# Low halves of the recurrence's gate weights: the subtraction moved from VectorE to GpSimd

### What does this kernel compute?

```python
def branch_inputs(t):
    z, xbc, dt_raw, q, f, v, g = _split(t @ w_in, IN_SIZES)
    ...
def merge(s, y, o):
    ys = rms_norm(y * silu(s['z']), ssd_nw, SSD_GROUPS)
    os_ = rms_norm(o, hg_nw, HG_HEADS) * silu(s['g'])
    return concatenate([ys, os_]) @ w_out
```

### Which lines change?

In the outputs stage the subtraction leaves VectorE's list, where it stood one step behind ScalarE's cast, and enters GpSimd's. There it is placed between the totals: after each pair of totals, all subtractions follow whose cast stands at least two steps ahead of the step at which the next pair is wanted, and then the products with the gate by the same rule. The 23 subtractions themselves, their sizes and their semaphores stay. (`wanted_at` is passed by the GpSimd part of `gla_outputs`; `take_low` is shared with the stage ahead, which has it on GpSimd already.)

```diff
         self.high_at = {h: max(1, finished(stream.per_half * (h - stream.slots + 1)) + 1) for h in self.halves}
-        self.low_at = {h: at + 1 for h, at in self.high_at.items()}
...
-        self.multiplied = self.gated
+        self.multiplied, self.split = self.gated, self.first_half
...
     def pool(self, pool, wanted_at):
 
+        while self.split in self.halves and self.high_at[self.split] + 2 <= wanted_at:
+            self.take_low(pool, self.split)
+            self.split += 1
         while self.multiplied < DT and self.evict_at[self.multiplied] + 2 <= wanted_at:
             self.gate_y(pool, self.multiplied)
             self.multiplied += 1
 
     def dve(self, dve, i):
         stream = self.stream
-        for h, at in self.low_at.items():
-            if at == i:
-                self.take_low(dve, h)
```

### Where does the old version spend its time?

The page is one execution under the profiler, slowest core; times in us unless marked ns, Lnnn a source line. Parts: engine busy times, 40 slices in busy tenths (PEclk is TensorE's granted clock), DMA queues, the critical chain, the costliest instruction groups (busy, mean ns, idle before and its releaser), DMA issues. The chain is left out here.

```text
span 2761.7 us, 42190 instructions
## 1 busy us (share of the span) xinstructions
PE 2595.7 (94%) x16298; PEld 2035.2 (74%) x16298; DVE 1664.4 (60%) x2633; ACT 1112.8 (40%) x1881; POOL 188.0 (7%) x186
## 2 busy tenths in 40 slices
PE   6978999987989999999999999999899998999998
PEld 3743698865768788887664788878588766888887
DVE  3537512267776688744898798853763676544432
ACT  3433311155663465422534555522322254355521
POOL 0006600013222000000000000000000000000000
PEclk9989999999999999999999999999999999999999
DMA  8734412211114233241121233331431001233232
GB/s 315 242 102 143 149 54 61 68 37 40 40 49 132 61 99 97 77 136 47 48 59 32 69 107 98 91 116 53 129 91 46 3 17 35 88 94 96 84 114 69
DMA packets 382088, 241.00 MB, mean 87 GB/s; under 512 B 7792, under 2 KB 353776, under 8 KB 381936
## 3 DMA queue, kind: packets, MB, share of 16 engines
q1 hardware_dynamic: 381936, 238.89, 28.5%
HBM read 236.24 MB, written 2.10 MB: 86 GB/s over the span
## 5 line engine op out<-in xcount | busy, mean ns | idle before, releaser
L1251 DVE SCALAR_TENSOR_TENSOR ffn_acc<-ffn_pad,cols_sb,ffn_acc 128x512 f32<-128x512 f32 x380 | 263.9, 748 | 32.1 <-ACT ffn_acc L1178 32.1
L249 PE MATMUL bank<-ffn_x_high,pre_high 128*128 128x512 f32 x528 | 207.3, 393 | 5.0 <-DVE ffn_x_low L523 3.7
L250 PE MATMUL bank<-ffn_x_low,pre_high 128*128 128x512 f32 x528 | 205.6, 389 | 0.0
L251 PE MATMUL bank<-ffn_x_high,pre_low 128*128 128x512 f32 x528 | 205.6, 389 | 0.0
L249 PE MATMUL bank<-ffn_x_high,ffn_w_high 128*128 128x512 f32 x528 | 205.5, 389 | 0.0
L250 PE MATMUL bank<-ffn_x_low,ffn_w_high 128*128 128x512 f32 x528 | 205.4, 389 | 0.0
L251 PE MATMUL bank<-ffn_x_high,ffn_w_low 128*128 128x512 f32 x528 | 205.4, 389 | 0.0
L249 PE MATMUL bank<-ffn_h_high,ffn_down_w_high 128*128 128x512 f32 (+1 forms) x546 | 199.6, 365 | 0.8 <-DVE ffn_h_low L1046 0.8
L250 PE MATMUL bank<-ffn_h_low,ffn_down_w_high 128*128 128x512 f32 (+1 forms) x546 | 198.4, 363 | 0.0
L251 PE MATMUL bank<-ffn_h_high,ffn_down_w_low 128*128 128x512 f32 (+1 forms) x546 | 198.4, 363 | 0.0
L811 ACT ACTIVATE ffn_down_w_high<-ffn_down_ring 128x1408 fp32r<-128x1408 f32 (+1 forms) x45 | 60.5, 1344 | 205.2 <-PE bank L251 185.2
(11 more groups left out here) (751 smaller groups left out, 6293.3 us busy)
## 6 DMA issues: line engine op xcount, KB each, us to landing
ada_ring<-in_ada_w SPq DMA_DIRECT2D x48, 1024.0 KB, 7.0
pre_ring<-in_ffn_w_up SPq DMA_DIRECT2D x88, 512.0 KB, 3.7
pre_ring<-in_ffn_w_in SPq DMA_DIRECT2D x44, 512.0 KB, 3.6
ffn_down_ring<-in_ffn_w_down SPq DMA_DIRECT2D x28, 704.0 KB, 4.5
pj_ring<-in_w_in SPq DMA_DIRECT2D x24, 512.0 KB, 3.8
ffn_down_ring<-in_ffn_w_out SPq DMA_DIRECT2D x14, 704.0 KB, 4.2
pre_ring<-in_conf_w SPq DMA_DIRECT2D x18, 512.0 KB, 4.9
gate_ring<-in_mix_w_in SPq DMA_DIRECT2D x32, 256.0 KB, 2.8
```

Source lines behind the costliest of these rows:

```text
L249: pe.matmul(bank, weights[0], acts[0], start=start, stop=False)
L250: pe.matmul(bank, weights[0], acts[1], start=False, stop=False)
L251: return pe.matmul(bank, weights[1], acts[0], start=False, stop=stop)
L1251: dve.scalar_tensor_tensor(out=dst, in0=src, scalar=conv_w(2 * i + j, n), in1=dst, op0=ALU.mult, op1=ALU.add).then_inc(tapped[j], 1)
```

### How fast was the old version?

| what | before |
|---|---|
| median of 3 runs | 2767.06 us (2764.38 to 2767.47) |
| the profiled execution: time, span | 2763.52 us, 2761.7 us |
| outputs stage, window 632 to 800 us: PE, DVE, ACT, POOL busy | 144.01, 122.55, 106.78, 45.29 us of 168 |
| L2633 on DVE in that stage: count, min / median / max | x23, 676 / 684 / 1516 ns |
| L2633 on POOL in the stage ahead of it (581 to 629 us): count, min / median / max | x9, 1267 / 1295 / 2175 ns |
| L2981 (`gk` from `gt`) on DVE in the stage: count, mean | x37, 725 ns |

### Did it help?

The edit hardly moved the run time (+0.30%).

The kernel became slower by about 8.5 us: 2776.01 us (median of 9 runs, 2772.71 to 2782.70) against 2767.49 us (9 runs, 2764.38 to 2772.86), a ratio of 1.0030 with a 95% interval of 1.0019 to 1.0040. The profiled execution took 2776.01 us, its span was 2774.2 us.

A forecast was written before the change was run, and what follows sets the result against it. The prediction took a loop through VectorE, ScalarE and TensorE to set the pace in the outputs stage's dense steps. Relief, collisions and late totals summed as -13 + 13 + 6 = +6 us, to 2773 us, range 2762 to 2785 us.

The forecast's parts named there:

- The relief: VectorE in the outputs stage: 23 subtractions, 17.6 us, removed; about twenty in dense steps, at most some 13 us off the path.
- VectorE's list sets the pace: Dense steps of each chunk: a loop of VectorE updates, ScalarE reorders, TensorE multiplies and VectorE merges sets the pace.
- The collisions: VectorE updates meeting GpSimd's subtractions in the outputs stage: four in five of 23 collide, 0.7 us each, 13 us lost.
- The late totals: GpSimd's totals, now behind subtractions, reach VectorE's updates late: some ten totals at 0.6 us each, 6 us.
- the wait for the cast: GpSimd's list: totals stand behind a subtraction that waits for a cast; in the second chunk up to 0.9 us late.
- The sum: Whole kernel: 13 us of relief against 13 us of collisions and 6 us of late totals, +6 us, 2773 us.
- The forecast's way to a faster kernel: Collisions fall into VectorE's waits for TensorE, totals come in time: some 9 us kept, 2758 us; chance of over 0.2% faster 0.2.

### Why was the prediction right, and where its terms were off?

The prediction was 2773 us, slower, from three terms: 13 us of relief for VectorE, 13 us lost again in collisions with GpSimd, and 6 us for GpSimd's decay totals, which VectorE's updates read and which would come late. The measured time is 2776.01 us against 2767.49 before, the direction is as forecast, and both costs are there. That they add up is not. The relief was smaller than forecast and the late totals cost more, both towards a slower kernel; the two costs overlap, which goes the other way, so that the sum comes within 3 us of the time in part by luck.

The main cause of the measured slowdown is the collision. The updates of VectorE read two tiles of SBUF; when GpSimd subtracts at the same time, which reads two as well, they are held up for most of the rest of the subtraction. The profile shows an update of 1.79 us in place of 0.68, started 0.06 us behind a subtraction of 1.30 us. When GpSimd instead filled columns with zeros for 1.27 us, in the same place of its list and started as close ahead of that update, the update took 0.68 us, and the kernel 2768.35 us (ratio to the kernel before 1.0000, 0.9991 to 1.0009) where the change had taken 2776.01 us (1.0030). The Trainium skill, in "SBUF — State Buffer", section "Who interferes with whom", says that a VectorE instruction with two inputs in SBUF contends with a GpSimd instruction that reads SBUF, and not with one that only writes it; the trace agrees, with 1.79 and 0.68 us. A part of the loss comes by way of TensorE: right behind stretches in which it waited, its granted clock fell to the lower level (1.2 GHz) four times in the stage, twice before, and its matmuls there took 158.3 us in place of 154.9.

- The relief: "at most some 13 us", and all 13 went into the sum. Over-sized. With the subtractions cut from 512 columns to 16 on VectorE itself the kernel gained 7.0 us (2761.59 against 2768.6 us), and with them cut to 16 columns on GpSimd about 10 us (2758.55). That VectorE's list sets the pace was right.
- The collisions: four in five, 0.7 us each, 13 us. The mechanism was right, the product near by luck: 15 of the 23 subtractions met an update, two in three, at 1.0 us each, 15.1 us. The updates of the stage as a whole grew by 12.7 us, as the product that makes `gq` from `q`, which in the kernel before ran beside GpSimd's totals, lost 3.4 us. Five of the 15 are of one pattern: the cast runs beside the update of `gk`, and its end starts the subtraction 0.03 to 0.07 us ahead of `gq`.
- The late totals: ten of them, 0.6 us each, 6 us. VectorE waited for totals 9 times, 16.5 us, where it had waited 4 times, 7.0 us. Where no subtraction collides, holding the totals up by the length of a subtraction cost 9.8 us (2768.35 us with fills of that length, 2758.55 us with 16 columns alone), so the term was under-sized. The prediction also counted the wait for the cast: with it kept and only the length gone, VectorE still waited 16.2 us for totals, and the kernel took those 2758.55 us, so that no cost of it can be seen.
- The sum: -13 + 13 + 6. This is the step that failed in its form: the costs overlap. With later totals put ahead of the subtractions in GpSimd's list and nothing else, VectorE's waits for totals fell from 16.5 to 7.1 us, but its updates grew by another 6.1 us and the kernel stayed at 2775.26 us. An update that needn't wait for totals meets a subtraction more often (18 of 23 in place of 15); that an update that stands still also gives the totals time to come is argued, not shown. From the 2759.16 us of the kernel with neither cost (totals ahead and fills), collisions alone lead to 2775.26, late totals alone to 2768.35, both to 2776.01: 16 and 9 us, and together 17, where the intervals allow some 3 us either way.
- The forecast's way to a faster kernel, collisions that fall into VectorE's waits for TensorE, did not come about. Its 2758 us is what the kernel takes where the cost is removed, not where it hides.

In the kernels with fills or 16 columns TensorE multiplies other low parts, in as many and as large products; that the values do not matter for the time was assumed. How the two costs would overlap with another order of the casts was not tried.

### What carries over to other kernels?

Before work goes from VectorE to an idle GpSimd, look at what VectorE runs at the moment when it will start: if GpSimd's instruction reads SBUF and VectorE's reads two tiles of it, as here, VectorE's is held up for most of what is left of GpSimd's (1.1 of 1.24 us here), and that can be more than VectorE's own time (0.68 us) which the move was to save. An engine with a low busy share may still make something that the critical engine reads soon after. Put new work behind that, but expect little from it while the two collide: here it gave 0.75 us with collisions and 9.2 us without. And a wait that grows in the profile is no proof of a cost: VectorE waited 7.0 us for totals in the kernel before, 21.9 us in one that was level with it, and 16.2 us in one that was 0.37% faster.

### What did the hardware show that was not expected?

- A fill on GpSimd leaves VectorE's two-input update alone (0.68 us beside a running fill), a subtraction of about the same length holds it for 1.1 us. That had been expected; what had not was that fills of that length still cost the kernel 9.8 us, by way of the totals behind them.
- The merge that reads one operand from PSUM (L3000) kept its pace while GpSimd was reading: 286 to 314 ns over all 40 in the changed kernel, of which 17 lay wholly inside instructions of GpSimd with two inputs. The one at 690.22 us, inside GpSimd's product with the gate (689.99 to 691.26 us), took 0.30 us.
- GpSimd is held up too when VectorE comes first: the subtraction at 743.09 us, started 0.34 us into an update of `gk`, took 1.51 us in place of 1.29, and the one at 636.94 us, beside the product that makes `gq` from `q`, 2.26 us. The prediction had counted 1.3 us for each; their mean was 1.42 us.
